# Output weights loaded inside attention, and a projection that waits for its weights by halves

## The edit

The output weights become two tiles, `wo0` and `wo1`, in the places of the gate weights `wg2` and `wg1`. GpSimd requests them in `attend`, each when the last product with those gate weights is done. The tiles of `merge` that lay there (`hT`, `wr`, the small tables) move to where the output weights were, the expert tiles `ed0` and `fd` trade places, and some tiles of `attend` are reordered so that `wg2` has a fixed address. In `project`, the first product of a block waits for the second half of its weights only at its fifth K step.

```diff
@@ project, TensorE
-                if j == 0 or jobs[j - 1][0] != b:
-                    for u in (2 * b, 2 * b + 1):
+                def arrived(k):
+                    if (j == 0 or jobs[j - 1][0] != b) and k % (KC // 2) == 0:
+                        u = 2 * b + k // (KC // 2)
                         pe.wait_ge(w_in[u % 4], 16 * (u // 4 + 1))
@@ in the K loops of the products
                     for k in range(KC):
+                        arrived(k)
                         last = pe.matmul(...
@@ attend
-        wg = [T.wg0, T.wg1, m.sb("wg2", [P, KC, 512])]
+        gb = m.sb("gb", [P, GJ, 512])
+        m.sb("past_wg2", [P, 4720])
+        wg = [T.wg0, T.wg1, nc.alloc_sbuf_tensor_at("wg2", [P, KC, 512], F32, offset=182752)]
         xt = m.sb("xt", [P, 2, D])
+        vm = m.sb("vm", [P, AH * HD])
+        on = m.sb("on", [P, AH * HD])
@@ attend, GpSimd
             pool.wait_ge(s_gj, GJ * PT + 1)
             pool.dma_start(T.wb1[:, :, :], A.w_branch[0]...[:, :, 512:]).then_inc(T.s_wb1, 16)
+            for n, c in enumerate((1, 0)):
+                pool.wait_ge(s_gj, GJ * PT + 2 + n)
+                pool.dma_start(T.wo[c][:, :, :], A.w_out[0]...[:, :, c * 512:c * 512 + 512]).then_inc(T.s_wo[c], 16)
@@ merge
-        wo = at("wo", [P, KC, D], 117216)
-        hT = at("hT_", [P, D], 211424)
-        wr = at("wr", [P, KC, LG], 215520)
+        hT = at("hT_", [P, D], 133600)
+        wr = at("wr", [P, KC, LG], 137696)
-        small = {"next": 216800}
+        small = {"next": 138976}
@@ merge, ScalarE
-            for c in (1, 0):
-                cols = slice(c * 512, c * 512 + 512)
-                act.dma_start(wo[:, :, cols], A.w_out[0]...[:, :, cols]).then_inc(s_wo[c], 16)
@@ merge, TensorE
-                    last = pe.matmul(ps[6 + c][:, :], mgT[:, k * P:(k + 1) * P], wo[:, k, c * 512:c * 512 + 512],
+                    last = pe.matmul(ps[6 + c][:, :], mgT[:, k * P:(k + 1) * P], T.wo[c][:, k, :],
                     if s == 1:
-                        pe.wait_ge(s_wo[1], 16)
+                        pe.wait_ge(T.s_wo[1], 16)
...
@@ program
-        T.ed = [at("ed0", d_shape, 182752), at("ed1", d_shape, 51168)]
+        T.ed = [at("ed0", d_shape, 117216), at("ed1", d_shape, 51168)]
-        T.fu, T.fd = at("fu", w_shape, 100832), at("fd", d_shape, 117216)
+        T.fu, T.fd = at("fu", w_shape, 100832), at("fd", d_shape, 182752)
+        T.wo = [at("wo0", [P, KC, 512], 182752), at("wo1", [P, KC, 512], 212960)]
+        T.s_wo = [m.sem(f"m_wo{c}") for c in range(2)]
```

More of the change, by code:

```diff
@@ L1114, in attend @@
         one = m.sb("one", [P, KVH])
-        vm = m.sb("vm", [P, AH * HD])
         mx = m.sb("mx", [P, AH])
@@ L1119, in attend @@
         es = m.sb("es", [P, AH])
-        on = m.sb("on", [P, AH * HD])
         V = T.V
@@ L1159, in attend @@
         GJ = 3
-        wg = [T.wg0, T.wg1, m.sb("wg2", [P, KC, 512])]
+        gb = m.sb("gb", [P, GJ, 512])
+        m.sb("past_wg2", [P, 4720])
+        wg = [T.wg0, T.wg1, nc.alloc_sbuf_tensor_at("wg2", [P, KC, 512], F32, offset=182752)]
         xt = m.sb("xt", [P, 2, D])
+        vm = m.sb("vm", [P, AH * HD])
+        on = m.sb("on", [P, AH * HD])
         xst = T.mixT[:, 0:2, HW:]
-        gb = m.sb("gb", [P, GJ, 512])
         qsq = big[:, 0:AH * HD]
@@ L1270, in _ @@
             pool.dma_start(T.wb1[:, :, :], A.w_branch[0].rearrange("(k p) n -> p k n", p=P)[:, :, 512:]).then_inc(T.s_wb1, 16)
+            for n, c in enumerate((1, 0)):
+                pool.wait_ge(s_gj, GJ * PT + 2 + n)
+                pool.dma_start(T.wo[c][:, :, :], A.w_out[0].rearrange("(k p) n -> p k n", p=P)[:, :, c * 512:c * 512 + 512]).then_inc(T.s_wo[c], 16)
         @block.scalar
@@ L1764, in merge @@
         wr_expert = tiny("o_wr_expert", [P, KC, NE])
-        s_wo = [m.sem(f"m_wo{c}") for c in range(2)]
         s_wr = m.sem("m_wr")
@@ L1887, in _ @@
             act.preload_act_table_set("natural_log_exp_and_others")
-            for c in (1, 0):
-                cols = slice(c * 512, c * 512 + 512)
-                act.dma_start(wo[:, :, cols], A.w_out[0].rearrange("(k p) n -> p k n", p=P)[:, :, cols]).then_inc(s_wo[c], 16)
             own = unit_experts(0)[0]
@@ L2111, in _ @@
                     if s == 1:
-                        pe.wait_ge(s_wo[0], 16)
+                        pe.wait_ge(T.s_wo[0], 16)
                     out(0).then_inc(s_po, 1)
```

## What the kernel has to compute

```python
def mixer_inputs(h, w_norm, w_in, lb, q_gain, k_gain):
    p = rms_norm(h, w_norm) @ w_in
    hq, hf, hv, hg, aq, ak, av, ga, gb = jnp.split(p, SPLITS, axis=-1)
...
def merge_branches(h, o_rec, g_rec, o_att, ga, gb, out_gain, w_branch, w_out):
    y_rec = rms_norm(o_rec, out_gain) * jax.nn.silu(g_rec.astype(jnp.float32))
    branch_rec = y_rec @ w_branch[:HGRN_WIDTH]
    branch_att = o_att.astype(h.dtype) @ w_branch[HGRN_WIDTH:]
    merged = jax.nn.sigmoid(ga) * branch_rec + jax.nn.sigmoid(gb) * branch_att
    return h + merged @ w_out
...
hp = merge_branches(hp, o_p, rec_p[4], att_p, ga_p, gb_p, *merge_w)
hp = moe(hp, *ffn_w)
```

## Where the time went without the edit

| what | value |
|---|---|
| time, median of 3 | 1735.56 us (1735.11 to 1736.09) |
| profiled execution: time, span | 1736.96 us, 1735.1 us |
| TensorE busy | 1643.8 us (95%) |
| VectorE, ScalarE, GpSimd busy | 29%, 28%, 12% |
| granted TensorE clock, mean | 0.98 |
| the two `w_out` loads, request to landing | 18.7 and 26.7 us |
| the two `w_branch` loads, request to landing | 8.8 and 10.9 us |
| DMA in 853 to 880 us | 0.90 busy, 323 GB/s |
| DMA in 820 to 853 us | 0.19 busy, 69 GB/s |

### One profiled run, no edit

How to read it: one execution, slowest core, us unless ns; L and a number is a source line. 1 busy time by engine, 2 the same in 40 slices (tenths; PEclk the granted TensorE clock), 3 DMA queues, 4 the chain that set the end, 5 groups by cost and what they waited for, 6 DMA issues and landing times. The chain is left out here.

```text
span 1735.1 us, 26481 instructions
## 1 busy us (share of the span) xinstructions
PE 1643.8 (95%) x10427; PEld 774.6 (45%) x10427; DVE 502.4 (29%) x1163; ACT 485.9 (28%) x1146; POOL 206.2 (12%) x195
## 2 busy tenths in 40 slices
PE   7999999999998999999989999959999999999996
PEld 3545575555564455555444554523333333333332
DVE  2111145565635332332323333322111110111110
ACT  2255225545533444554101001101111111111111
POOL 0000002222231000000100000021111111111112
PEclk9999999999998999999999999969999999999999
DMA  4342121101158200102353321637999999999983
GB/s 147 110 123 94 64 85 30 38 36 36 37 179 279 73 31 32 58 30 88 126 199 128 123 97 61 267 114 307 371 398 397 402 397 399 406 394 364 407 313 76
DMA packets 84515, 317.42 MB, mean 183 GB/s; under 512 B 18040, under 2 KB 41552, under 8 KB 70816
## 3 DMA queue, kind: packets, MB, share of 16 engines
q1 hardware_dynamic: 65392, 235.67, 35.7%
q10 hardware_dynamic: 6192, 54.54, 7.7%
q0 software_dynamic: 12832, 25.84, 5.7%
HBM read 280.92 MB, written 56.56 MB: 194 GB/s over the span
## 5 line engine op out<-in xcount | busy, mean ns | idle before, releaser
L2325 PE MATMUL ps<-eu,xsT 128*32 128x512 f32 x1152 | 171.3, 599 | 7.0 <-DMA fu<-w_expert_up 6.9
L2325 PE MATMUL ps<-eg,xsT 128*32 128x512 f32 x1152 | 173.4, 604 | 4.6 <-DVE hid L2272 3.2
L2325 PE MATMUL ps<-ed,hT 128*32 128x512 f32 x1152 | 169.6, 594 | 4.3 <-DMA fd<-w_expert_down 2.6
L1578 PE MATMUL ps<-wg,xt 128*128 128x512 f32 x384 | 173.3, 599 | 0.0
L2325 PE MATMUL ps<-fg,xsT 128*32 128x512 f32 x384 | 173.0, 605 | 0.0
L2325 PE MATMUL ps<-fu,xsT 128*32 128x512 f32 x384 | 171.0, 599 | 0.0
L2325 PE MATMUL ps<-fd,hT 128*32 128x512 f32 x384 | 169.3, 594 | 0.0
L2260 DVE TENSOR_TENSOR xsT<-ps,wnT 128x512 f32<-128x512 f32 x48 | 30.9, 686 | 454.1 <-PE ps L2333 454.1
L2067 PE MATMUL ps<-wo,mgT 128*128 128x512 f32 x288 | 127.6, 596 | 8.1 <-DMA wo<-w_out 5.3
L2223 ACT ACTIVATE ys<-ps,slots 128x512 f32<-128x512 f32 x48 | 30.4, 684 | 323.9 <-PE ps L2325 276.8
L2051 PE MATMUL ps<-wb,wide 128*128 128x512 f32 x256 | 112.6, 593 | 1.9 <-PEq L1090 1.9
(11 more groups left out here) (353 smaller groups left out, 2271.5 us busy)
## 6 DMA issues: line engine op xcount, KB each, us to landing
eg<-w_expert_gate SPq DMA_DIRECT2D x23, 2048.0 KB, 20.2
eu<-w_expert_up SPq DMA_DIRECT2D x23, 2048.0 KB, 20.2
ed<-w_expert_down SPq DMA_DIRECT2D x23, 2048.0 KB, 20.9
fg<-w_expert_gate ACTq DMA_DIRECT2D x7, 2048.0 KB, 18.3
fu<-w_expert_up ACTq DMA_DIRECT2D x7, 2048.0 KB
fd<-w_expert_down ACTq DMA_DIRECT2D x7, 2048.0 KB, 15.1
gt<-g_dram SPq DMA_DIRECT2D x9, 1024.0 KB, 6.0
g_dram<-gb SPq DMA_DIRECT2D x9, 768.0 KB, 3.3
```

What stands on the lines that cost most here:

```text
L1578: mm = pe.matmul(ps[2 + (n + j) % 2][:, :], x, wg[j][:, k, :], start=(k == 0), stop=(k == KC - 1))
L2325: last = pe.matmul(bank[c, :], rows[:, c], mine if q < 3 else other, start=start, stop=stop)
```

## Forecast, written ahead of the run

TensorE was taken to bound both places, busy 95% of the span and losing time to waits for weights. 1735.6 - 5.3 (output weights) - 1.5 (front) = 1728.8 us, range 1726.5 to 1732.0.

## Measured

Change in run time: -0.5%.

The changed kernel takes 1726.86 us (median of 5, 1725.96 to 1729.4) against 1735.56 us: a ratio of 0.995 with a 95% interval of 0.9936 to 0.9964, so 8.7 us less, with 6.2 to 11.1 us inside the interval. The forecast was 1728.8 us, within 1726.5 to 1732.0.

The account below looks back on a forecast made before the run.

Parts of the forecast that it names:

- 5.3 us of removed waits for the output weights: At merge's first two output products: both TensorE waits for output weights go, a gain of 5.3 us.
- 1.5 us at the front: At the projection's first product: it starts up to 1.6 us earlier, counted as 1.5 us gained at the end.
- The loads have time enough: Output weights requested in attention, the second half about 818.65, land by 845, over 20 us ahead of need.
- The collision feared on the other side: Branch weights' second half takes 26.7 us, lands 7 us after first use; time 1735.5 us; within 0.2% given 0.09.
- The gate load: Before the sample normalisation: VectorE's 6.80 us of idling should hide a late gate load.
- The moved places brought no gain: Tables and expert slots moved: they change addresses, not waits; no gain counted.

## Afterwards

### Why the prediction was right, and which of its terms were off

The forecast was 1728.8 us, as 5.3 us of removed waits for the output weights plus 1.5 us at the front; measured were 1726.86 us, inside the range and 0.4 us from its lower end. The waits went as said, and that made nearly all of the gain. The total held in part by luck: its first term was too small and its second too large.

**The main cause is the earlier request of the output weights.** Two kernels with the same places and the same projection, one that requested these weights in attention's end and one that requested them at merge's start, took 1727.64 and 1736.2 us: 8.6 us. Of the difference of their profiled spans, 7.8 us, the stretch around the first two output products holds 6.64 (35.05 against 28.41 us), the experts 0.87, the rest 0.3. The request moved from ScalarE to GpSimd as well, and no run moves it alone. But the longest of these loads from ScalarE took 26.7 us; as long a one from 818.62 us would have landed at 845 (an estimate from these two numbers), still 23 us ahead of need, so the moment is enough to end the waits.

**The loads have time enough, as said.** The forecast had them land by 845, over 20 us before their use. They landed by 838, and the first output product began at 868.78 with no wait. The Trainium skill, in "Trainium Kernel Development and Optimization" (Key Constraints), says that requests from the SyncE, ScalarE and GpSimd queues run on the same 16 DMA engines. The traces agree: with the request on GpSimd instead of ScalarE, the busy share of the core's 16 DMA engines went from 0.28 to 0.55 in 813 to 853 us, and from 0.90 to 0.49 in 853 to 880 us.

**The collision feared on the other side did not come.** The forecast's way to no gain had the branch weights' second half take 26.7 us beside the new loads and come late for its first use. It took 8.5 us, against 8.8 before, and so landed at about 822 us; before, its first product ran at 833.22 us. The gate load was not late either: VectorE first used those gates at 834.7 us, against 835.0 before.

**The 5.3 us for the output weights was too small.** This step took the price of a wait from the length of the wait. Measured at the instructions on either side, the two waits were worth 5.8 us in the trace of before and 6.8 and 6.6 us in two kernels that kept the late request. In those two kernels the extra is TensorE's clock: behind a wait of 3.8 or 4.2 us the 32 passes of the two output products took 16.59 and 16.41 us instead of 13.90, at a granted clock of 0.83 and 0.84 in that stretch. That is 2.5 to 2.7 us on top of the wait, while the second wait, 1.34 us in the trace of before, disappears under it. In the trace that the forecast was read from, the clock happened to stay at 1.00, so the row showed the cheap case. The 0.5 us by which that trace exceeds 5.3 lies in part in the two products themselves, 7.11 and 7.13 us one by one against 13.90 for both in a row. The times say more than the traced stretch: 7.6 us for the early request with its places against the kernel before, 8.6 against the kernel with the same places. The 1 to 2 us between are not traced to a row.

The Trainium skill, in "TensorE: Matmul & The Clock Gate" (What's actually happening), says that the throttled clock is the default state and activity releases it. In two of the three traces with the wait this agrees, with 0.83 and 0.84; in the third the clock was still full after 3.94 us of idling.

**The 1.5 us at the front was too much.** The start of the first product moved by 1.4 to 1.6 us as said, since the activations were ready at about 10.5 us and the first half of the weights had landed by then. The step that failed is the next one, which counted this start in full at the end of the kernel because all that follows hangs on TensorE or its results. With the wait by halves alone, the first product took 10.07 us instead of 9.33, the second product started 0.9 us earlier, and attention's tile at 590 us was 0.4 us earlier; the time was 1734.3 against 1735.26 us, a ratio of 0.9996 (0.9985 to 1.0007). In the whole change the second product did start 1.9 us earlier, and longer low-clock stretches around 250, 560 and 850 us then took all of it, with a granted clock of 0.74 against 0.83 around the first and the last. Over five traces, the kernels that wait by halves were ahead by 1.7 us at the second product, 0.9 at the tile and 0.15 at merge's first product, where their starts overlap with those of the others. That the low clock takes such a gain by rule isn't shown; its stretches differ from execution to execution by as much. How much of the front survives on average, between 2.6 us gained and 1.2 us lost, these runs leave open.

**The moved places brought no gain, as said.** With the places moved and everything requested as before, the kernel took 1736.2 us, a ratio of 1.001 (1.0001 to 1.0019). If that small loss is real, its cause was not found.

**The 11.0 us between the two profiled spans are not all the change's.** The experts' stage was 7.4 us shorter in the trace after, but the two kernels with the late request measured 571.4 and 571.7 us for it, against 570.9 and 569.5 with the early one. The trace of before, with 576.8 us, had a 2.72 us wait for expert weights at 1582.7 and a clock of 0.91 from 1580 to 1600. That a smaller share, 0.5 to 2.3 us by these four traces, comes from the change can't be excluded.

### What to carry to other kernels

The price of a TensorE wait is read from the instructions on both sides of it, in more than one execution: the wait's own row leaves out the slow restart that may follow it. A load that a stage needs at its start is best requested in the stage before, into places that its last use has just freed, and checked against what the same DMA stretch already carries. A microsecond gained far ahead of the end is looked for at several instructions on the way, in several traces: here the stretches at the low clock differed between executions by 1.4 us, as much as the gain that was sought.

### What the runs showed that was not expected

The same wait of about 4 us was followed by the low clock in two traces and not in a third, so one trace doesn't give its cost. The slow restart was 2.5 to 2.7 us, more than half of the wait itself.

The first product of 16 passes took 8.80, 9.33, 9.83, 9.97 and 10.07 us in the five traces, although its passes are the same work. Its first passes are about 0.85 us apart and the later ones 0.43, and the spread is in how many are slow; it is nearly as large as the gain that was sought there. The passes from 843.74 us in the trace of before, at a granted clock of 0.50, have the same 0.85 us, so this looks like the low clock. It isn't shown: the profile's clock column reads 1.00 from 11 to 22 us.

In the whole change's trace the small sample products of attention's end ran at a granted clock of 0.50 from 840 to 850 us. TensorE was busy all of these 10 us and 9.83 of the 10 us before them, so the low clock there follows no long wait; from 836.37 us on its work were these small products.
